# Second block's layer: the chain parts of the stick-breaking heads placed from dense step 5 on instead of step 4

### Which function is being tuned?

```python
def stick_breaking_attention(q, k, v):       # 8 heads of width 64, 512 tokens
    def block(i):                            # 128 queries at a time
        strict = (key_pos[None, :] < qpos[:, None])[None, None]
        z = jnp.einsum('bthd,bshd->bhts', qb, k).astype(jnp.float32) * (dh ** -0.5)
        log_beta = jax.nn.log_sigmoid(z)
        log_1m = jnp.where(strict, jax.nn.log_sigmoid(-z), 0.0)
        after = lax.cumsum(log_1m, axis=3, reverse=True) - log_1m
        a = jnp.where(strict, jnp.exp(log_beta + after), 0.0)
        return jnp.einsum('bhts,bshd->bthd', a.astype(v.dtype), v)
    ...

def hybrid_layer(x, ...):
    u = rms_norm_2(x, norm_g) * (1 + scale[:, None]) + shift[:, None]
    z = u @ w_in
    (aq, ak, av, ag, iq, ik, iw, bq, bk, bv, bg, cq, ck, cv, cg, ma, mb, mc) = jnp.split(z, SPLIT_OFFSETS, axis=-1)
    ya = dsa_attention(...)                  # top-k attention
    yb = swa_sinks_attention(...)            # window of 128
    yc = stick_breaking_attention(heads(cq, C_HEADS), heads(ck, C_HEADS), heads(cv, C_HEADS))
    yc = yc.reshape(bsz, seq, C_WIDTH) * jax.nn.silu(cg)
    merged = (jax.nn.sigmoid(ma) * (ya @ w_br_a) + jax.nn.sigmoid(mb) * (yb @ w_br_b)
              + jax.nn.sigmoid(mc) * (yc @ w_br_c))
    return x + gate[:, None] * (merged @ w_out)
```

### What was edited?

The walk that places the parts begins to place, and to count cost, at dense step 5 instead of step 4. The total of the counted costs loses one step of 33, and an eighth of it is the distance between heads, so all stops after the first move too. No instruction is added or taken away; only the order in which the engines meet them differs.

```diff
@@ -1438,12 +1438,12 @@
             silu(0, q, 1)
 
             cost = {"rope": 9, "dup": 9, "dup_add": 9, "dots": 6, "turn_iw": 3, "turn_bv": 4}
-            total = sum(cost.get(st["kind"], 33) for st in steps[4:])
+            total = sum(cost.get(st["kind"], 33) for st in steps[5:])
             head = total / 8
             stops = [(h * head + at, what, h) for h in range(8) for at, what in ((0, "logits"), (0, "front"), (67, "logs"), (100, "sums"), (100, "subtract"), (134, "back"))]
             spent, part = 0, 0
             for i, st in enumerate(steps):
-                if i >= 4:
+                if i >= 5:
                     while part < len(stops) and spent >= stops[part][0]:
                         place(*stops[part][1:])
                         part += 1
```

### What does the profiler show before the change?

The page is one execution under the profiler, slowest core; times in us unless marked ns, Lnnn a source line. Parts: engine busy times, 40 slices in busy tenths (PEclk is TensorE's granted clock), DMA queues, the critical chain, the costliest instruction groups (busy, mean ns, idle before and its releaser), DMA issues. The chain is left out here.

```text
span 4016.8 us, 45112 instructions
## 1 busy us (share of the span) xinstructions
PE 3608.9 (90%) x17600; PEld 2411.1 (60%) x17600; DVE 1693.3 (42%) x2970; ACT 1080.5 (27%) x1673; POOL 38.6 (1%) x42
## 2 busy tenths in 40 slices
PE   7999987999979999969999859989999779898998
PEld 6766674444458766664444436656766566566666
DVE  5456633122246556431222332368543233576433
ACT  3233321011133333210110223332332043233321
POOL 1000000000001000000000000000000000000000
PEclk8999998999989999989999989989999989899999
DMA  3321138999821411249999541111122321111212
GB/s 117 113 78 64 61 123 344 424 423 424 360 82 63 133 53 53 95 179 418 424 424 423 209 189 53 53 42 53 64 78 105 148 95 53 42 57 54 79 70 99
DMA packets 117627, 644.75 MB, mean 161 GB/s; under 512 B 18564, under 2 KB 28804, under 8 KB 48312
## 3 DMA queue, kind: packets, MB, share of 16 engines
q1 hardware_dynamic: 117432, 642.10, 40.5%
HBM read 631.54 MB, written 14.70 MB: 161 GB/s over the span
## 5 line engine op out<-in xcount | busy, mean ns | idle before, releaser
L1568 PE MATMUL ps<-normed_T_hi,ring_split 128*128 128x512 f32 (+1 forms) x1952 | 640.0, 410 | 40.2 <-PEq L257 14.2
L1568 PEld LDWEIGHTS ps<-normed_T_hi,ring_split 128*128 128x128 f32 (+1 forms) x1952 | 370.8, 193 | 154.2 <-issue 44.4
L1568 PE MATMUL ps<-normed_T_lo,ring_split 128*128 128x512 f32 (+1 forms) x976 | 389.1, 399 | 0.0
L2212 PE MATMUL ps<-normed_T_hi,ring_split 128*128 128x512 f32 x1024 | 340.0, 414 | 9.2 <-DVE branches L2474 7.6
L1844 DVE TENSOR_TENSOR ring_split<-weight_ring,ring_split 128x2048 fp32r<-128x2048 f32 x76 | 174.0, 2289 | 301.2 <-ACT ring_split L1729 301.2
L2212 PEld LDWEIGHTS ps<-normed_T_hi,ring_split 128*128 128x128 f32 x1024 | 195.4, 194 | 83.7 <-issue 32.7
L1568 PEld LDWEIGHTS ps<-normed_T_lo,ring_split 128*128 128x128 f32 (+1 forms) x976 | 187.8, 192 | 42.8
L2212 PE MATMUL ps<-normed_T_lo,ring_split 128*128 128x512 f32 x512 | 204.6, 400 | 0.0
L1624 PE MATMUL ps<-branches 128*128 128x512 f32 x384 | 173.0, 593 | 1.6 <-DVE work L1918 1.6
L1141 PE MATMUL ps<-weight_ring,projected 128*64 128x512 f32 x768 | 167.9, 593 | 0.0
L1729 ACT ACTIVATE ring_split<-weight_ring 128x2048 fp32r<-128x2048 f32 x76 | 144.7, 1907 | 36.2 <-DMA weight_ring<-in_w_slabs 28.4
(11 more groups left out here) (419 smaller groups left out, 6317.3 us busy)
## 6 DMA issues: line engine op xcount, KB each, us to landing
weight_ring<-in_w_slabs SPq DMA_DIRECT2D x78, 1024.0 KB, 4.8
weight_ring<-in_w_exp_gate SPq DMA_DIRECT2D x48, 1024.0 KB, 17.0
weight_ring<-in_w_exp_down SPq DMA_DIRECT2D x48, 1024.0 KB, 12.3
weight_ring<-in_w_exp_up SPq DMA_DIRECT2D x48, 1024.0 KB, 20.7
weight_ring<-in_w_branch_gate SPq DMA_DIRECT2D x32, 1024.0 KB, 4.9
spare_weights<-in_w_exp_up SPq DMA_DIRECT2D x32, 1024.0 KB, 21.3
spare_weights<-in_w_exp_gate SPq DMA_DIRECT2D x32, 1024.0 KB, 20.5
spare_weights<-in_w_exp_down SPq DMA_DIRECT2D x32, 1024.0 KB, 15.9
```

The costliest lines, as they stand in the source:

```text
L1568: ins = e.matmul(dst, lhs(k, m), rhs(k, m), start=k == 0 and m == 0, stop=k == KD - 1 and m == 2)
L2212: ins = e.matmul(dst, lhs(k, m), rhs(k, m), start=k == 0 and m == 0, stop=k == KD - 1 and m == 2)
```

### How long did it take before?

| | |
|---|---|
| median of the runs | 4021.69 us |
| fastest run | 4020.19 us |
| the profiled execution, its own time | 4018.59 us |
| its span in the trace | 4016.8 us |
| TensorE busy | 3608.9 us, 90% |
| VectorE busy | 1693.3 us, 42% |
| ScalarE busy | 1080.5 us, 27% |
| DMA | 644.75 MB, mean 161 GB/s |

### What did the forecast say?

TensorE was taken to bound the kernel where the change acts. Per layer, 20 us lost plus 0 to 7 at the lower clock, less 9 won, gave 22 to 36 us slower in two layers: 4051 us, range 4030 to 4066.

### Did it help?

The kernel now needs 0.68% more time.

The changed kernel takes 4049.83 us (median; 4043.97 to 4052.06) against 4021.69 us before: 28.1 us more. The ratio is 1.0068, with a 95% interval of 1.0054 to 1.0083. The forecast was 4051 us, in a range of 4030 to 4066.

A forecast was written before the change was run, and what follows sets the result against it.

The forecast's parts named there:

- The mechanism: Where a head's ScalarE chain stands just ahead of a new slab's split, VectorE waits for ScalarE and TensorE for VectorE.
- Head 0 gains about 9 us a pass: At step 4, first of slab 2's steps: the 6.52 us wait and 2.4 us of slow step after it go.
- Heads 1, 2 and 3 lose about 5 us each: Fronts move before steps 10, 14 and 19, each losing a 5.5 us step as cover; about 5 us lost each.
- Heads 4, 5 and 7 lose 3, 1 and 1 us, head 6 nothing: Later heads' fronts, moved to steps 24, 34 and 49, lose 3, 1 and 1 us; head 6, still at 40, none.
- 0 to 7 us a pass at the lower clock after new waits: TensorE work after new waits runs at the lower clock, costing 0 to 7 us more in each layer.
- The sum: 22 to 36 us in two passes: Lost 20 us a layer plus 0 to 7, less 9 won: 11 to 18, in two layers 22 to 36.
- The way to the other side: Lost cover costs less than half, as other engines run ahead; head 0's 18 us gain remains: about 4008 us.

### Why was the prediction right?

The main cause of the slowdown: the change gives the first head's chain a better place and takes the good places of heads 1 to 3 away. A head's chain on ScalarE (copy, absolute value, exponential and logarithm of its logits) takes 6.35 us. Moved one dense step on, the chains of heads 1 to 3 stand just ahead of the first step of a new weight slab (head 3's with one short rope step between). ScalarE then makes the slab's high part only behind the chain, VectorE waits in its subtraction of the low part and evicts nothing, and TensorE runs out of PSUM banks after one dense step (24 matmuls) instead of two: waits of 5.78, 5.79 and 7.51 us in each pass, where there were 0.35, 0.35 and 2.29. With only the slab's high part made ahead of these three chains, and all else as changed, the kernel took 3997.0 us instead of 4049.8 (0.9943 and 1.0068 of the kernel before, each by runs beside it).

The mechanism came as forecast, and so did the three large waits. That the time also lies near the middle of the range is in part luck, as the items on the later heads, the clock and the sum show.

- *Head 0 gains about 9 us a pass.* Right. In the first pass the wait of 6.52 us and about 2.4 us of slow matmuls behind it went. With head 0's three parts moved alone the kernel was 14.05 us faster, 7.0 a pass; with them put back in the changed kernel it was 19.6 us slower, 9.8 a pass.
- *Heads 1, 2 and 3 lose about 5 us each.* Right by waits: +5.43, +5.44 and +5.22 us. The step of reasoning that carried it was to count the dense steps that TensorE still has between a head's logits and the eviction that it needs; the time from the chain's start to the freed bank stayed 11.2 us before and after.
- *Heads 4, 5 and 7 lose 3, 1 and 1 us, head 6 nothing.* Each size was off, the sum was nearer: by waits +1.6, +2.6 and +2.7 us, and -0.4 for head 6, together 6.5 where 5 were put.
- *0 to 7 us a pass at the lower clock after new waits.* Right in kind and at the upper end in size: in the stretches behind the waits of heads 1, 2 and 3 TensorE was busy 2.1, 1.9 and 3.3 us longer in the first pass (0.8 of the 3.3 behind a further wait, of 3.65 us at head 4), 7.3 together, with the granted clock at 0.91, 0.90 and 0.86 instead of 1.00, 1.00 and 0.98. The Trainium skill, "TensorE: Matmul & The Clock Gate", section "HAM oscillation — how this bites in real kernels", tells of waits for a DMA in which the clock gate throttles TensorE again, so that the matmuls behind them start cold. The traces agree, here for waits of 5.78 to 7.51 us for VectorE.
- *A gain that had not been forecast.* In the stretches that hold the waits of heads 5 and 7 TensorE's busy time fell by 4.5 and 3.6 us in the first pass and by 4.4 and 1.7 in the second. In head 5's it fell from 32.58 to 28.04 us, at a granted clock of 0.90 instead of 0.78. Before, the exponential that ends head 4's work stood between the evictions of small dot products, the products behind them waited 0.47 and 0.73 us, and the next head's logits ran at the lower clock (matmul pairs of 1.65 us against 0.91 after).
- *The sum: 22 to 36 us in two passes.* Measured 28.1 by the medians; 13 us in the first pass and 15 up to the same point of the second by the trace. In the first pass 22.6 us of lost waits, where 20 were put, and 8.3 of slower matmuls stand against 9.8 won up to head 1's wait and 8.1 of the gain that had not been forecast. The second pass runs alike, with 22.1 us of lost waits and 6.1 of that gain. Without the gain it would have been about 21 us a pass, 42 in two: above the 22 to 36, though within the range for the time, near its upper end.
- *The way to the other side, that the lost cover costs less than half, for about 4008 us.* It did not happen: each lost step of 5.5 us came back as a wait of over 5. Its 4008 us also left only about 4 us for what is lost; with 18 us won and anything up to half of 40 lost, its own premise gives 4004 to 4024.

That VectorE cannot evict past a waiting subtraction is what the changed kernel's trace shows at head 1: the ScalarE part of the eviction of the step before was done at 2468.6 us, VectorE stood idle for 16.82 us until 2480.89, then made its subtraction, and evicted only at 2483.09. It agrees with the Trainium skill, "PSUM — Partial Sum Buffer", section "Engine vs sequencer instructions", by which the queues of ScalarE and VectorE are strictly first in, first out.

The other reading, that the smaller distance between heads (139.6 for 143.75) does the harm, is not needed for heads 1 to 4: by the costs in the code, starting at step 5 with the old distance would put them before the same steps 10, 14, 19 and 24, and the new distance with the old start would leave them before 9, 13, 18 and 23. For heads 5 and 6 it would differ (35 and 43 for 34 and 40), and that was not tried.

### What carries over to other kernels?

When a shared order list places a long chain on one engine, look at what stands right behind it on that engine and who waits for that: a short copy that another engine needs belongs ahead of the chain, where here it left no wait in its place and made the kernel 48.8 us faster (28.1 us above the kernel before, then 20.7 below). Price a move of such a chain by counting the work that the bound engine still has until the eviction that it lacks; here chain length less cover, 11.2 less 5.5 us, came within 0.1 us of two of the three waits. A rule that shifts all chains at once should be read for every one of them: here one wait of 6.5 us was freed at the price of three new ones.

### What was not expected of the hardware?

- TensorE's clock also fell without a long wait. In the kernel before, the matmuls slowed at 2609 us, in a stretch of short products (dot products and logits over 64 rows) whose waits were 0.47 and 0.73 us. The same products after, with waits of 0.47 and 0.20 us among them, ran at full speed (TensorE's timelines, before and then after):

```profile
2607.88 0.70 PE L1605 MATMUL ps<-branches 64*128 64x256 f32 x2 [0.73 <-ACT work L1763]
...
2609.79 1.65 PE L1636 MATMUL ps<-projected 64*128 64x384 f32 x2
```
```profile
2622.85 1.12 PE L1591 MATMUL ps<-residual,constants 128*128 128x512 f32 x2 [0.20 <-ACT work L1763]
...
2625.37 0.91 PE L1636 MATMUL ps<-projected 64*128 64x384 f32 x2
```

  The stretch from 2590 to 2627 us before had a granted clock of 0.78, its counterpart after 0.90; both begin with a slow dense step behind a longer wait (2.27 and 1.45 us). The difference is no accident of one pass: the logits ran slowly in both passes of the kernel before and at full speed in both of the changed one. What tells the two cases apart the runs do not settle.
- A change of ScalarE's function table cost its load and no more: in the chain of head 1 after the change, the exponential starts 1.31 us after the absolute value, where no load stands between (2473.89 and 2475.20 us), and the logarithm 2.58 us after the exponential, at 2477.78 us, with a load of 1.28 us between.
